# A kernel of two transformer blocks: SBUF buffers allocated in another order, at multiples of 1024 or 4096 bytes

## The edit

Nine small buffers change their place in the order of allocation; sizes, types, operations and waits stay. `u_low0`, `u_low1`, `rstd_row`, `iota`, `gain` and `iota16` come first: 2 x 1024 + 1024 + 512 + 320 + 64 = 3968 bytes per partition. Then come `raw`, `hi`, `lo` (multiples of 4096 bytes each), then `w_hi` and `w_lo` (1024 bytes each, four of them), then `xt` and `hall`. Before, `raw` came first, and `w_hi` and `w_lo` lay behind `iota16` (64 bytes) and `token` (8 bytes).

```diff
+        u_low_t = [sb(f"u_low{s}", T) for s in range(2)]
+        rstd_row = sb("rstd_row", T)
+        iota = sb("iota", P)
+        gain = sb("gain", 80)
+        iota16 = sb("iota16", 16)
         raw = [sb(f"raw{s}", BLOCK) for s in range(RAW_SLOTS)]
         hi = [sb(f"hi{s}", BLOCK, F32R) for s in range(SPLIT_SLOTS)]
         lo = [sb(f"lo{s}", BLOCK, F32R) for s in range(SPLIT_SLOTS)]
+        w_hi = [sb(f"w_hi{s}", T, F32R) for s in range(2)]
+        w_lo = [sb(f"w_lo{s}", T, F32R) for s in range(2)]
         xt_t = sb("xt", 32 * T, F32R)
...
         hall = sb("hall", 32768)
         ident = sb("ident", P)
-        iota = sb("iota", P)
-        iota16 = sb("iota16", 16)
         place = sb("place", T, U32)
         picked = sb("picked", T)
         token = sb("token", 2)
-        u_low_t = [sb(f"u_low{s}", T) for s in range(2)]
...
         gate_first = sb("gate_first", GATE_GROUP * T)
-        w_hi = [sb(f"w_hi{s}", T, F32R) for s in range(2)]
-        w_lo = [sb(f"w_lo{s}", T, F32R) for s in range(2)]
...
-        gain = sb("gain", 80)
-        rstd_row = sb("rstd_row", T)
```

## The program it belongs to

```python
proj = rmsnorm(x, g_norm1) @ w_in                     # and likewise w_uq, w_ukv, w_o_*, w_out, w_q
a = gelu(einsum('chkd,cd->chk', expert_u[ec], hc))    # the kernel: all 16384 experts for all 256 tokens
out = einsum('chk,chkd->cd', gates * a, expert_v[ec]) # the same; gates of experts not picked are zero
...                                                   # second block: two more in/out projections
```

## Baseline

| | |
|---|---|
| median time of three runs | 3052.89 us |
| profiled execution: its own time | 3050.78 us |
| its span in the profile | 3049.0 us |
| mean granted TensorE clock | 0.999 of full speed |
| VectorE busy / ScalarE busy | 2104.6 us (69%) / 1603.7 us (53%) |
| matmuls of the projections, L603, L604, L605 | 1924 each, 1892 of them with 512 columns |
| matmuls of the first expert matrix, L832, L833 | 2304 each |
| matmuls of the second expert matrix, L902, L903, L904 | 1024 each |

### Its profile

The page is one execution under the profiler, slowest core; times in us unless marked ns, Lnnn a source line. Parts: engine busy times, 40 slices in busy tenths (PEclk is TensorE's granted clock), DMA queues, the critical chain, the costliest instruction groups (busy, mean ns, idle before and its releaser), DMA issues.

```text
span 3049.0 us, 45687 instructions
## 1 busy us (share of the span) xinstructions
PE 3019.8 (99%) x14774; PEld 2518.6 (83%) x14774; DVE 2104.6 (69%) x4141; ACT 1603.7 (53%) x2956; POOL 478.9 (16%) x335
## 2 busy tenths in 40 slices
PE   8999999999999999999999999999999999999999
PEld 7888887788888888888888888888878888887887
DVE  5568777766888888766666666666665776678865
ACT  5445564554555555555555555555564445556654
POOL 0000000000087777770000000000000000000000
PEclk9999999999999999999999999999999999999999
DMA  7877554566577777776666666666566556654355
GB/s 239 258 255 240 178 166 139 179 188 203 179 187 187 187 187 187 187 186 192 229 213 214 209 208 214 206 219 215 187 188 194 181 161 192 194 180 131 119 159 180
DMA packets 198303, 588.01 MB, mean 193 GB/s; under 512 B 54689, under 2 KB 55329, under 8 KB 197137
## 3 DMA queue, kind: packets, MB, share of 16 engines
q1 hardware_dynamic: 149920, 539.82, 56.8%
q0 software_dynamic: 47936, 46.06, 7.8%
q10 hardware_dynamic: 304, 0.30, 0.0%
HBM read 565.00 MB, written 21.10 MB: 192 GB/s over the span
## 4 chain that ended last, share of the span: by engine, by line
PE 94%; DVE 4%; DMA 1%; issue 1%; ACT 1%; SPq 0%; DVEq 0%; ACTq 0%
PE bank L832 18%; PE bank L603 13%; PE bank L605 13%; PE bank L604 13%; PE bank L833 9%; PE bank L902 8%; PE bank L903 8%; PE bank L904 8%; PE bank L573 1%; DVE lo L1504 1%; PE bank L668 1%; PE bank L680 0%; DVE nmax L1673 0%; DMA raw<-in_w_narrow 0%; DMA raw<-in_w_att 0%
## 5 line engine op out<-in xcount | busy, mean ns | idle before, releaser
L1065 ACT ACTIVATE hi<-raw 128x512 fp32r<-128x512 f32 (+1 forms) x2042 | 1284.6, 632 | 1347.9 <-PE bank L605 617.3
L1504 DVE TENSOR_TENSOR lo<-raw,hi 128x512 fp32r<-128x512 f32 (+1 forms) x2042 | 1388.6, 692 | 806.0 <-ACT hi L1065 772.0
L832 PE MATMUL bank<-xt,hi 128*128 128x512 f32 x2304 | 813.6, 398 | 0.1
L603 PE MATMUL bank<-hi,xt 128*128 128x512 f32 (+1 forms) x1924 | 767.9, 399 | 8.1 <-DVE lo L1504 7.9
L605 PE MATMUL bank<-hi,xt 128*128 128x512 f32 (+1 forms) x1924 | 750.0, 390 | 0.0
L604 PE MATMUL bank<-lo,xt 128*128 128x512 f32 (+1 forms) x1924 | 747.9, 389 | 0.0
L833 PE MATMUL bank<-xt,lo 128*128 128x256 f32 x2304 | 646.5, 281 | 0.0
L832 PEld LDWEIGHTS bank<-xt,hi 128*128 128x128 f32 x2304 | 432.8, 188 | 107.3 <-issue 0.4
L456 POOL DMA_INDIRECT gates_scratch<-picked,place x256 | 421.9, 1648 | 270.5 <-DVE picked L2034 164.6
L833 PEld LDWEIGHTS bank<-xt,lo 128*128 128x128 f32 x2304 | 435.1, 189 | 0.0
L603 PEld LDWEIGHTS bank<-hi,xt 128*128 128x128 f32 x1924 | 362.6, 188 | 83.6 <-issue 9.9
(11 more groups left out here) (224 smaller groups left out, 1552.4 us busy)
## 6 DMA issues: line engine op xcount, KB each, us to landing
raw<-in_w_u SPq DMA_DIRECT2D x256, 512.0 KB
raw<-in_w_v SPq DMA_DIRECT2D x256, 512.0 KB
raw<-in_w_ein SPq DMA_DIRECT2D x128, 512.0 KB
raw<-in_w_oin SPq DMA_DIRECT2D x72, 512.0 KB
raw<-in_w_att SPq DMA_DIRECT2D x64, 512.0 KB
raw<-in_w_gate SPq DMA_DIRECT2D x64, 512.0 KB
gates_scratch<-u_low POOLq DMA_DIRECT2D x16, 1024.0 KB, 7.4
raw<-in_w_out SPq DMA_DIRECT2D x32, 512.0 KB
```

Source lines behind the costliest of these rows:

```text
L603: pe.matmul(acc, xh, h_[:, s], start=first, stop=False)
L832: pe.matmul(acc[:, :], h_[:, s], xt[:, tile].rearrange("p w t -> p (w t)"), start=first, stop=False)
L1065: act.activation(hi[d][:, c], raw[s][:, c], ACT.Copy).then_inc(hi_ready, 2 // parts)
L1504: dve.tensor_tensor(lo[d][:, c], raw[s][:, c], hi[d][:, c].bitcast(F32), ALU.subtract)\
```

## On the chip

Run time went down by 0.82%.

| | before | after |
|---|---|---|
| median of five runs | 3052.78 us (3052.17 to 3053.32) | 3027.94 us (3017.22 to 3032.40) |
| ratio | | 0.9918, 95% interval 0.9905 to 0.9930 |
| profiled execution / its span | 3050.78 / 3049.0 us | 3027.94 / 3026.1 us |

The kernel became faster by 0.8%.

A forecast was written before the change was run, and what follows sets the result against it. TensorE, busy for 99% of the span, was taken to bound the kernel. About 18 us back in the second expert matrix turned 3053 into 3035 us, range 2990 to 3056; possible gains elsewhere were left out of the sum.

The forecast's parts named there:

- only the time between two matmuls could change: Whole kernel: no instruction, byte or wait goes away, so only faster TensorE reads from rounder addresses could help.
- 6 ns per matmul, 18 us: Second expert matrix: w_hi and w_lo cost 6 ns per matmul; 3 x 1024 matmuls give back about 18 us.
- at a rounder place: Projections against second expert matrix: TensorE reads a buffer faster from a rounder address; addresses may explain 3 to 7 ns.
- 5.7 us per ns in the projections: Projections: one ns on each of 5676 full matmuls would be another 5.7 us; no row gauged the other buffers' gain.
- a neighbour's activity: Projections: nine matmuls take 2.04 or 2.07 us; a neighbour moves the pace about as much as addresses might.
- strongest way to the other side: Projections: reads meet writes of hi and lo more often, 227 ns becomes 230, adding 19 us, 3072 us; slower 0.12.

## Afterwards

### Why the prediction was right in its size and wrong in its reason

The main cause: in the second expert matrix `w_hi` and `w_lo` are the stationary operands and `hi` and `lo` move past them. Counted beyond a multiple of 512 bytes, `w_hi` and `w_lo` started at 224 before and `hi` and `lo` at 128, 96 bytes apart; after, all of them start at 0, and each matmul of this stage takes 226.5 instead of 234.1 ns (600 us over 2649 and 2563 matmuls). The stage went from 719.1 to 695.7 us, and this is all of the gain; the stages ahead of it and behind it changed by no more than 0.4 us.

- The prediction said that TensorE bounds the kernel and that only the time between two matmuls could change. That was right: with the same 14774 matmuls TensorE was busy 23.4 us less, and the idle time ahead of these matmuls stayed at 1.3 us. The Trainium skill, "TensorE: Matmul & The Clock Gate", section "Back-to-back issue gap", says that in a stream of weight loads and matmuls the spacing is set by both. Here the spacing fell from 234.1 to 226.5 ns while the weight load's own record stayed at 188 ns; how the two share in the spacing no run here shows.
- It read 6 ns per matmul, 18 us, from the difference between the second expert matrix (233 ns) and the projections (227 ns). The direction was right and the term was too small: 7.6 ns over 3072 matmuls is 23.3 us. It forecast 3035 us within 2990 to 3056, and 3027.94 us were measured.
- The step that failed is the reason: that TensorE reads `xt` faster because it starts "at a rounder place" than `w_hi` and `w_lo`. In the kernel before, moving these two to a multiple of 64 bytes gave back 2.0 us of 23.4, and moving them 96 bytes lower, to the place of `hi` and `lo` within 512, gave back 23.2 us. In the changed kernel, with the buffers of all operands pushed 32 bytes off their round starts, the stage stayed at 695.9 us. Equal starts count, round ones don't. That the size came close is in part luck: the stage used as the measure, the projections, happened to have equal starts, and the change, which made starts round, happened to make them equal. The Trainium skill, "SBUF — State Buffer", section "Operand start alignment", asks of an operand only that it starts at a multiple of its element size, as a matter of legality. Every start here keeps that rule, and the pace still differs by 7.6 ns.
- It left open what the other buffers' new starts would bring, with 5.7 us per ns in the projections. They brought nothing: the projections took the same time to 0.4 us. There `xt`, `hi` and `lo` had equal starts before as well. Where that was broken, by moving either `xt` or `hi` and `lo` by 32 bytes, the kernel took 3062 us, with 28 to 30 us lost ahead of the first expert matrix and behind the second, where the projections lie.
- It noted that one stretch of the projections ran at 230 ns and another at 227 without any change of address, and put this down to a neighbour's activity. The slower stretch keeps its 2.07 us for nine matmuls after the change, so it has no part in the gain. In the trace before, ScalarE and VectorE make fifteen writes of `xt` from 2580 to 2620 us, around the slower stretch, and none from 2280 to 2320 us, around the other; whether these writes slow the matmuls was not tried.
- Its strongest way to the other side was that equal starts within 4096 bytes make TensorE's reads meet the writes of `hi` and `lo`, for 3072 us (above the 3056 us at which its range ended). It did not happen: nine matmuls of the projections still take 2.04 us. It could not have come from the change in this stage, as `raw`, `hi`, `lo` and `xt` all started 128 bytes beyond a multiple of 4096 before and all start at one after.

### What to carry to other kernels

Where a stage is bound by back-to-back matmuls, compare the starts of the stationary and the moving buffers, and give them equal starts (equal within 512 bytes was enough here). With `w_hi` and `w_lo` put back behind the small buffers in the changed kernel, a single 8-byte buffer (it takes up 32) set them 32 bytes off, and the stage took 716.2 instead of 695.7 us, 3% more. Measure each stage by itself, as the first expert matrix lost nothing by unequal starts. Read the pace from the starts in the timeline stage by stage: two stages with like matmuls and unlike paces can differ by the layout alone, with no wait to show for it. And when a layout helps, shift all of it by a small amount before calling alignment the cause.

### What the runs showed of the hardware

- In the second expert matrix, distances of 32, 64, 96 and 160 bytes between the starts (within 512 bytes) of `w_hi` and `w_lo` and those of `hi` and `lo` gave 233.2, 233.2, 234.1 and 233.2 ns per matmul of 512 columns; distance 0 gave 226.5 ns, and 226.6 ns with all starts 32 bytes further. Tiles within `xt`, `w_hi` and `w_lo` lie 512 bytes apart and run at the faster pace, so a distance of 512 is as good as none. Distances of 128 and 256 bytes were not tried, and no run shows what in the chip makes the difference.
- The first expert matrix, with `hi` or `lo` stationary and `xt` moving, does not follow this rule. With equal starts it ran at 353 ns per pair (one matmul of 512 columns and one of 256) in some profiled executions and at 346 ns in others: 350 us over 1983 and 2021 matmuls, and 820.9 and 808.1 us for the stage. With starts 32 bytes apart, by moving `xt` or by moving `hi` and `lo`, it took 807.0 us in both profiles, and the twenty executions of these two kernels lie between 3060.94 and 3063.75 us, where thirty-one of the kernel before spread from 3037.91 to 3054.07 us. What picks the pace with equal starts stays open.
